# Attention and post-attention layernorm as two interleaved instruction streams per tile

## What was changed

`gen_attn` and `gen_wln` become two streams each. Stream 0 takes blocks 0 and 2 of the tile, stream 1 blocks 1 and 3. The second stream has its own score buffers, `yatt`, denominators, layernorm statistics, y1 and hbA (y1b and hbAb lie in `ovl`). A set of finished blocks stands in for the counter of attended blocks. The next x block of a stream is loaded when its earlier block has been added, where before it was loaded one block ahead. Calls of `layernorm` in `gen_C` only pass the output in its new form.

```diff
@@ -342,11 +342,11 @@
         Vv = [fw.sbuf("V%d" % i, [128, 4, 130], BF16) for i in range(2)]
         uu = [fw.sbuf("u%d" % i, [128, 4, 512], BF16) for i in range(2)]
         lnb = {}
-        for nm in ("A", "C0", "C1"):
+        for nm in ("A0", "A1", "C0", "C1"):
             lnb[nm] = (fw.sbuf("st" + nm, [128, 12], F32), fw.sbuf("mv" + nm, [128, 2], F32),
                        fw.sbuf("ve" + nm, [128, 1], F32), fw.sbuf("rstd" + nm, [128, 1], F32))
-        den = fw.sbuf("den", [128, 8], F32)
-        rden = fw.sbuf("rden", [128, 8], F32)
+        dens = [fw.sbuf("den%d" % j, [128, 8], F32) for j in range(2)]
+        rdens = [fw.sbuf("rden%d" % j, [128, 8], F32) for j in range(2)]
         y1 = fw.sbuf("y1", [128, D], F32)
         h1 = [fw.sbuf("h1_%d" % i, [128, D], F32) for i in range(4)]
         hbA = fw.sbuf("hbA", [128, D], BF16)
@@ -367,9 +367,12 @@
         yTo = o
         yTb = [carve("yT%d" % i, 8 * 128) for i in range(4)]
         dT = carve("dT", 4 * 512); qT = carve("qT", 4 * 512)
-        EE = [carve("E%d" % i, 512) for i in range(4)]
-        yatt = carve("yatt", 512)
-        stageA = yTb + [dT, qT, yatt] + EE
+        EEs = [[carve("E%d_%d" % (j, i), 512) for i in range(4)] for j in range(2)]
+        yatts = [carve("yatt%d" % j, 512) for j in range(2)]
+        y1b = carve("y1b", 2048)
+        hbAb = carve("hbAb", 1024)
+        assert o <= 32 * 512, o
+        stageA = yTb + [dT, qT, y1b, hbAb] + yatts + EEs[0] + EEs[1]
         aT3 = ovl[:, :].rearrange("p (c t) -> p c t", t=512)
         yT4 = ovl[:, yTo:yTo + 4096].rearrange("p (b c t) -> p b c t", b=4, c=8)
         dT3 = dT.ap.rearrange("p (c t) -> p c t", t=512)
...
@@ -511,13 +514,15 @@
             yield
-            fw.op(DVE, lambda h: h.tensor_tensor(hbuf.ap[:], wap, B.ap[:], op=ALU.add), reads=[wb, B], writes=[hbuf], c=1.2)
+            fw.op(DVE, lambda h: h.tensor_tensor(hbuf[1], wap, B.ap[:], op=ALU.add), reads=[wb, B], writes=[hbuf[0]], c=1.2)
...
-        def gen_attn(t):
+        def gen_attn(t, s2):
             par = t % 2
-            for b in range(4):
+            EE = EEs[s2]; yatt = yatts[s2]; den = dens[s2]; rden = rdens[s2]
+            for b in (s2, s2 + 2):
                 gbl = t * 4 + b
                 first = (gbl == 0)
                 if b == 0:
@@ -686,18 +692,19 @@
                                   reads=[bo, rden], writes=[yatt], c=0.32, done=dn)
                     yield
                 yield from transpose_to(yatt, lambda k: yatt.ap[:, k * 128:(k + 1) * 128], 4, yTb[b], yT4[:, b, 4:8, :])
-                prog["attn"] = gbl
-
-        def gen_wln(t):
+                attn_done.add(gbl)
+
+        def gen_wln(t, s2):
             wo = wost[t]
             p0 = t * PT
-            xf_next = load_xf(t * 4)
-            for b in range(4):
+            if s2 == 0:
+                y1_b, y1_ap, hb_b, hb_ap = y1, y1.ap[:], hbA, hbA.ap[:]
+            else:
+                y1_b, y1_ap, hb_b, hb_ap = y1b, y1b.ap.bitcast(F32), hbAb, hbAb.ap
+            xfs = load_xf(t * 4 + s2)
+            for b in (s2, s2 + 2):
                 gbl = t * 4 + b
-                xfs = xf_next
-                if b < 3:
-                    xf_next = load_xf(gbl + 1)
-                while prog["attn"] < gbl:
+                while gbl not in attn_done:
                     yield
                 for hf in range(2):
                     (bk,) = yield from nbg()
@@ -707,18 +714,22 @@
                                                                               start=(c == 0), stop=(c == 7)),
                               reads=[yTb[b], wb_], writes=[bk], signal=(c == 7))
                     yield
-                    fw.op(DVE, lambda h, bk=bk, hf=hf, xfs=xfs: h.scalar_tensor_tensor(y1.ap[:, hf * 512:(hf + 1) * 512],
+                    fw.op(DVE, lambda h, bk=bk, hf=hf, xfs=xfs: h.scalar_tensor_tensor(y1_ap[:, hf * 512:(hf + 1) * 512],
                                                                                        xfs.ap[:, hf * 512:(hf + 1) * 512], ALPHA, bk.ap[:],
                                                                                        op0=ALU.mult, op1=ALU.add),
-                          reads=[xfs, bk], writes=[y1], c=0.7, done=fb(bk))
-                    yield
+                          reads=[xfs, bk], writes=[y1_b], c=0.7, done=fb(bk))
+                    yield
+                if b == s2:
+                    xfs = load_xf(gbl + 2)
                 while gbl >= 4 and (gbl - 4) not in cst["read"]:
                     yield
-                yield from layernorm("A", (y1, y1.ap[:]), (y1, y1.ap[:]), G1, B1, (h1[b], h1[b].ap[:]), hbA)
-                yield from transpose_to(hbA, lambda k: hbA.ap[:, k * 128:(k + 1) * 128], 8, xT, xT.ap[:, :, b * 128:(b + 1) * 128])
-            release(p0 + 4); release(p0 + 5)
-            yield
-            prog["wln"] = t
+                yield from layernorm("A%d" % s2, (y1_b, y1_ap), (y1_b, y1_ap), G1, B1, (h1[b], h1[b].ap[:]), (hb_b, hb_ap))
+                yield from transpose_to(hb_b, lambda k: hb_ap[:, k * 128:(k + 1) * 128], 8, xT, xT.ap[:, :, b * 128:(b + 1) * 128])
+            wln_cnt[t] = wln_cnt.get(t, 0) + 1
+            if wln_cnt[t] == 2:
+                release(p0 + 4); release(p0 + 5)
+                yield
+                prog["wln"] = t
 
         def gen_B(t):
             p0 = t * PT
...
@@ -825,9 +836,10 @@
         def main_line():
             for t in range(4):
                 yield from gen_Apre(t)
-                prog["attn"] = t * 4 - 1
-                fw.spawn(gen_attn(t))
-                fw.spawn(gen_wln(t))
+                fw.spawn(gen_attn(t, 0))
+                fw.spawn(gen_attn(t, 1))
+                fw.spawn(gen_wln(t, 0))
+                fw.spawn(gen_wln(t, 1))
                 while prog["wln"] < t:
                     yield
                 yield from gen_B(t)
```

More of the change, by code:

```diff
@@ L520, in build_nc @@
         wost = {}
+        attn_done = set()
+        wln_cnt = {}
         st_ = {"xb_next": None}
@@ L784, in gen_C @@
                 hbc = hbC[cp]
-                yield from layernorm("C%d" % cp, (h1[b], h1[b].ap[:]), (hs, hs.ap[:]), G2, B2, (hs, hs.ap[:]), hbc)
+                yield from layernorm("C%d" % cp, (h1[b], h1[b].ap[:]), (hs, hs.ap[:]), G2, B2, (hs, hs.ap[:]), (hbc, hbc.ap[:]))
                 cst["read"].add(gbl)
```

## What the kernel has to compute

```python
z = x @ w_in                                  # [pool group | q | k | v]
y_pool = pool_mixer(u_pool, w_pool, pool_scale)
y_attn = sliding_window_attention(q, k, v, sinks)   # window 128, 8 query heads, 2 kv heads
mix = concatenate([y_pool, y_attn]) @ w_out
h = layer_norm(alpha * x + mix, ln1_g, ln1_b)
ff = square(relu(h @ w_ff1)) @ w_ff2
h = layer_norm(alpha * h + ff, ln2_g, ln2_b)
gate = sigmoid(h @ w_ple_gate + b_ple_gate)
out = h + gate * (p @ w_ple)
```

## The kernel as it stood

| what | value |
|---|---|
| time, median of 2 runs (range) | 1118.21 us (1077.08 to 1159.35) |
| time of the profiled execution | 1080.98 us |
| its span on the slowest core, core 7 | 1079.4 us |
| spans of the 8 cores | 1070.3 to 1079.4 us |
| mean granted clock of the cores | 0.874 to 0.879 |
| PE (TensorE) busy | 816.2 us, 76% of the span |
| DVE (VectorE) busy | 400.3 us, 37% |
| ACT (ScalarE) busy | 247.9 us, 23% |
| POOL (GpSimd) busy | 229.7 us, 21% |
| software DMA queue | 103.59 MB, its packets 69.0% of 16 engines' span |

### Profiler output for the unedited kernel

How to read it: one execution, slowest core, us unless ns; L and a number is a source line. 1 busy time by engine, 2 the same in 40 slices (tenths; PEclk the granted TensorE clock), 3 DMA queues, 4 the chain that set the end, 5 groups by cost and what they waited for, 6 DMA issues and landing times.

```text
span 1079.4 us, 12249 instructions; the slowest of 8 cores (1070.3 to 1079.4 us)
## 1 busy us (share of the span) xinstructions
PE 816.2 (76%) x4312; PEld 383.5 (36%) x4312; DVE 400.3 (37%) x639; ACT 247.9 (23%) x487; POOL 229.7 (21%) x227
## 2 busy tenths in 40 slices
PE   0675469997696649999398558999598566999955
PEld 0342224443343324444244223444244222444422
DVE  1015433202354643300446553410344563330055
ACT  1144013200224313300125322310023431320011
POOL 1301321112231231111413132111223213111032
PEclk9986789999798669999699778999789776999977
DMA  9997049997459509999649707999818922999401
GB/s 188 132 151 116 20 60 160 165 146 104 69 101 195 105 11 149 168 147 139 89 78 188 135 1 100 166 159 141 114 53 105 212 45 31 164 166 146 69 20 59
DMA packets 112270, 123.26 MB, mean 114 GB/s; under 512 B 11729, under 2 KB 104017, under 8 KB 112210
## 3 DMA queue, kind: packets, MB, share of 16 engines
q0 software_dynamic: 106736, 103.59, 69.0%
q1 hardware_dynamic: 5474, 18.89, 5.1%
HBM read 217.66 MB, written 8.39 MB: 209 GB/s over the span
## 4 chain that ended last, share of the span: by engine, by line
PE 70%; DVE 12%; DMA 9%; issue 4%; ACT 3%; POOL 1%; DVEq 0%; ACTq 0%; POOLq 0%
PE bk L732 22%; PE bk L749 21%; PE bk L706 8%; DMA xb<-x 7%; PE bk L795 5%; PE bk L469 4%; PE bk L545 3%; PE bk L488 2%; DMA ws<-w_in 2%; DVE stA L503 2%; DVE hbA L514 2%; DVE y L512 2%; ACT ovl L684 2%; PE bk L798 2%; PE bk L803 1%
## 5 line engine op out<-in xcount | busy, mean ns | idle before, releaser
L732 PE MATMUL bk<-xT,ws 128*128 128x512 bf16 x1024 | 232.2, 391 | 4.6 <-ACT xT L461 2.5
L749 PE MATMUL bk<-ws,ovl 128*128 128x512 bf16 x1024 | 221.7, 379 | 7.6 <-DVE ovl L739 7.6
L732 PEld LDWEIGHTS bk<-xT,ws 128*128 128x128 bf16 x1024 | 102.5, 100 | 133.4 <-issue 19.5
L739 DVE TENSOR_TENSOR ovl<-rl 128x512 bf16<-128x512 f32 x128 | 88.6, 692 | 154.9 <-ACT rl L737 154.9
L749 PEld LDWEIGHTS bk<-ws,ovl 128*128 128x128 bf16 x1024 | 100.2, 98 | 129.1 <-issue 9.6
L179 POOL DMA_DIRECT2D ws<-w_ff x64 | 56.6, 885 | 306.3 <-PE bk L732 203.1
L737 ACT ACTIVATE rl<-bk 128x512 f32<-128x512 f32 x128 | 76.4, 597 | 185.1 <-PE bk L732 184.2
L756 DVE SCALAR_TENSOR_TENSOR h<-h,bk 128x512 f32<-128x512 f32 x32 | 19.8, 682 | 211.0 <-PE bk L749 211.0
L461 ACT ACTIVATE xT<-bk 128x1024 bf16<-128x1024 bf16 x25 | 25.6, 1024 | 309.5 <-PE bk L469 309.5
L706 PE MATMUL bk<-ws,ovl 128*128 128x512 bf16 x256 | 87.2, 512 | 1.6 <-ACT ovl L461 1.6
L469 PE MATMUL bk<-ident,xb 128*128 128x128 bf16 x136 | 16.0, 291 | 80.3 <-DMA xb<-x 80.2
(11 more groups left out here) (99 smaller groups left out, 760.2 us busy)
## 6 DMA issues: line engine op xcount, KB each, us to landing
ws<-w_ff POOLq DMA_DIRECT2D x64, 1024.0 KB, 17.2
ws<-w_in POOLq DMA_DIRECT2D x8, 1024.0 KB, 12.0
xf<-x SPq DMA_DIRECT2D x16, 512.0 KB, 10.7
ws<-w_out POOLq DMA_DIRECT2D x8, 1024.0 KB, 11.7
ws<-w_ple_gate POOLq DMA_DIRECT2D x8, 1024.0 KB, 10.8
out<-h SPq DMA_DIRECT2D x16, 512.0 KB, 2.9
xb<-x POOLq DMA_DIRECT2D x17, 256.0 KB, 12.1
ws<-w_in POOLq DMA_DIRECT2D x8, 256.0 KB, 6.8
```

Source lines behind the costliest of these rows:

```text
L732: fw.op(PE, lambda h, bk=bk, k=k, fc=fc, w1=w1: h.matmul(bk.ap[:], w1[:, k, fc * 128:(fc + 1) * 128], xT.ap[:, k, :], start=(k == 0), stop ...
L739: fw.op(DVE, lambda h, r=r, c=c: h.tensor_tensor(aT3[:, c, :], r.ap[:], r.ap[:], op=ALU.mult), reads=[r], writes=[aT], c=0.62)
L749: fw.op(PE, lambda h, c=c, j=j, b=b, w2=w2, acc=acc: h.matmul(acc[b].ap[:], aT3[:, c, b * 128:(b + 1) * 128], w2[:, j, :], start=(c == 0), ...
```

## Forecast, written ahead of the run

No engine was taken to fill the four stages, 282 us together; a serial layernorm chain bounded them. Overlapped, they were to take about 200 us, so 1081 - 82 = 999 us; predicted 1000 us, range 975 to 1035.

## Timing with the edit

The kernel now needs 4.0% less time.

| | before | after |
|---|---|---|
| time, median us (range, runs) | 1078.64 (1077.08 to 1159.35, 8) | 1036.43 (1034.03 to 1038.26, 9) |
| ratio, 95% interval | 1 | 0.9601 (0.9581 to 0.962) |
| span of the slowest core in the profile, us | 1079.4 | 1038.8 |
| stage of tile 0, 1, 2, 3, us | 78.7, 66.7, 67.7, 69.7 | 72.2, 57.8, 54.6, 60.1 |
| the four stages together, us | 282.8 | 244.7 |

The kernel became 4.0% faster, about 43 us by the ratio; 999 us had been forecast, with 1035 us as the upper end of the range.

A forecast was written before the change was run, and what follows sets the result against it.

The forecast's parts named there:

- the serial layernorm chain: From one block's w_out matmuls to the next block's, through addition, statistics, normalization and transposes: 13.9 us, said to set the stage's length.
- neither gain nor lose: FFN after each stage: weights that fit the slots should still arrive in time, so its 115.1 us in tile 1 stays.
- The feared way to no gain: DMA part of the no-gain case: the earlier FFN runs into DMA already at a share of 1.02.
- a stage of 49 us: First score matmul to first FFN matmul of a tile, with two overlapping streams and the tail: about 49 us.
- 11 us for the first two attention blocks: Start of each stage: two attention blocks side by side, sharing VectorE and ScalarE, about 11 us.
- two rounds of pairs at 17 to 19 us: Two block chains overlapped per round, 17 to 19 us each, above one chain's 13.9 because they share VectorE and TensorE.
- about 200: Four shortened stages together: about 200 us, 82 less than the 282 before the change.
- VectorE's 38.7 us per stage: VectorE's busy time in a stage before the change, taken as nearly 20 us per pair of blocks.
- The prediction's rival: Misestimated costs put one stream's instructions before the other's ready ones; 5 us more per stage, 1101 us; slower by over 2%: 0.03.

## Afterwards

### Why the direction was right and the size was not

**What made the kernel faster.** Splitting both attention and layernorm into two streams took 4.0% off (1036.4 us against 1078.6). Neither half does it: with the layernorm split alone the kernel took 1063.4 us, 1.6% less, with the attention split alone 1083.4 us, no difference. Either serial line was enough to hold the stage between QKV and FFN at its length: with attention serial it ended 49.9 us into tile 1's stage and the last block's 16.6 us of w_out and layernorm could only follow, 66.5 us in all; with the layernorm serial, the attention was done after 32.9 us and the chains, 13.5 us apart, ended after 69.1. The prediction named only the serial layernorm chain of 13.9 us per block as what sets the stage, which is half of the mechanism. It split both in its sum, so this did not spoil the number.

**FFN and DMA.** The prediction said that the FFN would neither gain nor lose by starting earlier. Right: outside the four stages the span was 796.6 us before and 794.1 after, and tile 1's FFN 115.1 and 115.5 us. The feared way to no gain, a collision with saturated DMA, did not occur.

**The step that failed: a stage of 49 us,** made of 11 us for the first two attention blocks and two rounds of pairs at 17 to 19 us. The stages measured 72.2, 57.8, 54.6 and 60.1 us, 244.7 instead of about 200. Three things stand behind that:

- *The main cause, VectorE and GpSimd holding each other up: 22 us.* The sum took VectorE's 38.7 us per stage as it stood in the serial kernel. There a VectorE pass of the layernorm and GpSimd's 128x1024 addition fell together too, but VectorE's pass started 0.04 us ahead in most blocks, and GpSimd waited: 3.39 us instead of 2.34, which nobody waited for. In the changed kernel the other stream's or attention's instructions stand between VectorE's passes, GpSimd starts first, and VectorE waits: 11 passes took 2.1 to 3.4 us instead of 0.8 or 1.2, 20.3 us in all, where before it was one. With the addition left out (the residual then lacks ln1_b) no pass is stretched, and the changed kernel took 1016.1 us, ratio 0.9394 instead of 0.9601; in the kernel before the same edit was worth 0.2%. No run keeps the addition and lays VectorE's two passes back to back again. A pair of blocks took 23.9 us in tile 0 where 17 to 19 were forecast, and 4.1 of that were two stretched passes.
- *Tile 0's order: 6 us.* The prediction's rival named wrong estimates in the fixed order, but priced them by the matmuls. The one that counted was that of a DMA: the scheduler put the arrival of the first two x blocks at 117 and 119 us, and so laid the first residual addition behind attention work, 11.4 us after its matmuls had ended. With this estimate mended tile 0's stage fell from 72.2 to 59.9 us and the time by 6 us. The 78.7 us of the same stage before the change, 9 to 12 more than in the others, had shown that something was particular to tile 0, and the sum gave it 49 us like the rest.
- *The bare size of the first part.* With both removed the time is at a ratio of 0.9325, 1006 us, and the stages at 55.4, 52.2, 53.0 and 53.2 us, 213.8 together. What is left is in the terms up to the first normalized pair: 11 us and one round at 17 to 19 were to make 28 to 30, and measured 36 to 40. The second round measured 13.5 to 14.5, less than forecast. The sum sized both rounds alike, by half of VectorE's work each. In the timelines the last block is attended 29 to 34 us into the stage, before the first pair is normalized, so the first part carries all of the attention and the second round none. That this is the reason for the miss is argued from the timelines, and no run tests it.

Against the time: the two removed causes, 22 and 6 us alone and 30 together, make up most of the 37 us by which the forecast of 999 was below 1036. The last 7 are a balance. The stages with both removed are 14 us above the forecast's 200, but outside them that profiled execution (1006.9 us) has 793 us where the forecast left 799 (1081 less 282), so luck hides part of the third miss.

### What to carry to other kernels

When work is overlapped, the durations of the serial version do not carry over for VectorE and GpSimd: look for the large GpSimd instructions of the chain and ask which engine will now start first where the two meet, the partner in the same block included. What stood back to back in VectorE's queue no longer does once a second stream is laid in between. In a trace it shows as a maximum duration far above the minimum of the same instruction. Before one serial chain is split, measure the next one beside it, since here each half of the change alone was worth 1.6% and nothing. And where the order of in-order queues is fixed by estimates, read the estimates of transfers too: here two wrong arrival times cost 6 us.

### What was unexpected of the hardware

Even GpSimd's small operations of 128x1 lengthened under VectorE's passes. In the changed kernel the rstd operation took 0.57 us with VectorE in its statistics, and 1.53 when it started at 127.73 under the pass of L515 (127.61 to 128.83):

```profile
125.39 0.57 POOL L511 TENSOR_TENSOR rstdA<-veA,cm 128x1 f32<-128x1 f32 x1
...
126.95 0.63 POOL L510 TENSOR_SCALAR veA<-mvA 128x1 f32<-128x1 f32 x1 [0.99 <-DVE mvA L508]
...
127.73 1.53 POOL L511 TENSOR_TENSOR rstdA<-veA,cm 128x1 f32<-128x1 f32 x1
```

It ends 0.4 us after the pass. The second stream's next pass waits for it, and VectorE stands idle for 0.54 us ahead of that pass, with the large addition in place and with it left out. No run isolates its price.
